# Two adaLN chunks of a decoder block moved from the projection stage to the last expert item

**Profile.** How to read it: one execution, slowest core, us unless ns; L and a number is a source line. 1 busy time by engine, 2 the same in 40 slices (tenths; PEclk the granted TensorE clock), 3 DMA queues, 4 the chain that set the end, 5 groups by cost and what they waited for, 6 DMA issues and landing times.

```text
span 1359.1 us, 20522 instructions
## 1 busy us (share of the span) xinstructions
PE 1236.6 (91%) x7543; PEld 539.8 (40%) x7544; DVE 362.0 (27%) x884; ACT 262.6 (19%) x623; POOL 28.4 (2%) x24
## 2 busy tenths in 40 slices
PE   4898999989999899988889998888899988889995
PEld 1775676744333333322233433222333322223431
DVE  2544577554121112111111112111112111112113
ACT  1534465342111111111111111111111111111111
POOL 0007000000000000000000000000000000000000
PEclk9899999998999999999999999999999999999998
DMA  9989734570799989999997999999979999998995
GB/s 333 356 310 347 279 126 142 190 247 1 291 409 410 372 332 410 410 409 410 410 410 276 410 410 409 410 410 409 399 301 410 410 410 409 409 410 308 411 409 221
DMA packets 138018, 470.43 MB, mean 346 GB/s; under 512 B 9021, under 2 KB 9610, under 8 KB 137866
## 3 DMA queue, kind: packets, MB, share of 16 engines
q1 hardware_dynamic: 137466, 468.41, 88.6%
q10 hardware_dynamic: 528, 1.70, 0.3%
HBM read 469.04 MB, written 1.05 MB: 346 GB/s over the span
## 4 chain that ended last, share of the span: by engine, by line
PE 45%; DMA 24%; SPq 24%; issue 3%; DVE 2%; ACT 1%; DVEq 0%; ACTq 0%
PE ps L884 25%; SPq L501 23%; DMA ring<-in_w_exp_dram 20%; PE pss L632 2%; PE pss L634 2%; PE pss L633 2%; PE pss L814 2%; DMA ring<-in_w_ada_dram 2%; PE ps L876 2%; DMA ring<-in_w_in_dram 1%; PE pss L917 1%; PE ps L632 1%; PE pss L601 1%; PE ps L633 1%; PE ps L634 1%
## 5 line engine op out<-in xcount | busy, mean ns | idle before, releaser
L884 PE MATMUL ps<-ring,xe 128*64 128x512 f32 x2368 | 546.6, 599 | 43.4 <-DMA ring<-in_w_exp_dram 40.7
L884 PEld LDWEIGHTS ps<-ring,xe 128*64 128x64 f32 x2368 | 159.5, 136 | 358.8 <-issue 233.0
L884 PE MATMUL ps<-ring,aT 128*64 128x512 f32 x1184 | 274.4, 598 | 25.4 <-DMA ring<-in_w_exp_dram 24.8
L1758 DVE TENSOR_SCALAR zg<-ps 128x256 f32<-128x256 f32 x74 | 31.4, 425 | 493.7 <-PE ps L884 493.7
L884 PEld LDWEIGHTS ps<-ring,aT 128*64 128x64 f32 x1184 | 79.7, 136 | 186.7 <-issue 143.9
L1253 ACT ACTIVATE sg<-zg 128x256 f32<-128x256 f32 x74 | 30.9, 417 | 443.6 <-DVE zg L1758 443.6
L1779 DVE SCALAR_TENSOR_TENSOR ye_lo<-ps,wslot,ye_hi 128x512 fp32r<-128x512 f32 x37 | 27.8, 751 | 320.8 <-ACT ye_hi L1278 320.8
L1052 ACT ACTIVATE aT<-ps 128x256 f32<-128x256 f32 x74 | 28.4, 384 | 282.5 <-PE ps L908 282.5
L1379 DVE TENSOR_TENSOR p_lo<-ring,p_hi 128x1024 fp32r<-128x1024 f32 x52 | 67.7, 1312 | 56.4 <-ACT p_hi L1052 54.2
L632 PE MATMUL pss<-p_hi,hT_hi 128*128 128x512 f32 x144 | 59.8, 415 | 8.4 <-DVE p_lo L1379 8.4
L1052 ACT ACTIVATE p_hi<-ring 128x1024 fp32r<-128x1024 f32 x52 | 54.3, 1059 | 58.6 <-PE pss L634 29.1
(11 more groups left out here) (270 smaller groups left out, 869.8 us busy)
## 6 DMA issues: line engine op xcount, KB each, us to landing
ring<-in_w_exp_dram SPq DMA_DIRECT2D x384, 1024.0 KB, 18.2
ring<-in_w_ada_dram SPq DMA_DIRECT2D x12, 2048.0 KB, 10.0
ring<-in_w_in_dram SPq DMA_DIRECT2D x11, 2048.0 KB, 11.7
ring<-in_w_proj_a_dram SPq DMA_DIRECT2D x2, 2048.0 KB, 8.7
ring<-in_w_out_dram SPq DMA_DIRECT2D x2, 2048.0 KB, 8.3
ring<-in_w_proj_b_dram SPq DMA_DIRECT2D x1, 2048.0 KB, 7.4
x<-in_x_dram SPq DMA_DIRECT2D x2, 512.0 KB, 10.1
gt<-in_b_ada_dram SPq DMA_DIRECT2D x2, 512.0 KB, 12.0
```

The costliest lines, as they stand in the source:

```text
L884: last = nc.tensor.matmul(bank(b)[tile * SLOTS:(tile + 1) * SLOTS, :], lhs, rhs[:, cols + tile * COLS:cols + (tile + 1) * COLS], start=sta ...
L1758: nc.vector.tensor_scalar(zg[:, :], z[:, 0:COLS:2], LIMIT, None, ALU.min).then_inc(gate_ready, 1)
```

**Timings so far.**

| what | value |
|---|---|
| median of three runs | 1363.32 us |
| the profiled execution | 1360.9 us, span 1359.1 us |
| TensorE busy | 1236.6 us (91%) |
| VectorE, ScalarE, GpSimd busy | 362.0, 262.6, 28.4 us |
| mean DMA rate, bytes | 346 GB/s, 470.43 MB |
| granted TensorE clock, mean | 0.986 |
| 102 to 136 us: TensorE busy, clock, DMA share | 30.07 us, 0.95, 0.99 |
| 306 to 340 us: TensorE busy, clock, DMA rate | 30.77 us, 0.83, 1 GB/s |
| SyncE's wait for the item tables (`items_ready`), ended at 328 us | 30.4 us |
| GpSimd: `b1_ready` signalled | 134.8 us |
| last item: first matmul | 1318.6 us |

**Computes.**

```python
mod = silu(c) @ w_ada + b_ada
sh1, sc1, gt1, sh2, sc2, gt2 = split(mod, 6)
h = rmsnorm(x, g_pre_mix) * (1 + sc1) + sh1
z = h @ w_in                                  # 1024 x 5632: q, k, v, u, gates
...                                           # differential attention, pooling
mixed = (gate_a * y_a + gate_b * y_b) @ w_out
x = x + gt1 * rmsnorm(mixed, g_post_mix)
h = rmsnorm(x, g_pre_ffn) * (1 + sc2) + sh2
for e in range(32):                           # top 4 of 32 experts for each token
    f += comb[:, e] * (clamped_swiglu(h @ w1[e] + b1[e]) @ w2[e] + b2[e])
x = x + gt2 * rmsnorm(f, g_post_ffn)
```

**Modification.** The two chunks `ADA_GATE2` leave `CHUNKS`; the other six are placed as 1, 1, 1, 1, 2 after w_in chunks 2 to 6, where there were 1, 1, 2, 2, 2. Their weights and the gain `g_post_ffn` are loaded into buffers of their own once `h2_ready` and `logits_done` are complete. Their modulation, copy, spread and use are put into the last item (`not ahead`), in banks 5 and 6.

```diff
-ADA_LATER = ADA_COLS2 + ADA_GATE1 + ADA_GATE2
+ADA_LATER = ADA_COLS2 + ADA_GATE1
-AFTER = {2: [0], 3: [1], 4: [2, 3], 5: [4, 5], 6: [6, 7]}
+AFTER = {2: [0], 3: [1], 4: [2], 5: [3], 6: [4, 5]}
...
+        gate_w = sb("gate_w", [P, 2, SLOT])
+        gpost2 = sb("gpost2", [P, D])
+        gate_row = sb("gate_row", [P, 2, COLS])
...
                 load_unit(0, j)
+            sp.wait_ge(h2_ready, 2 * NT)
+            sp.wait_ge(logits_done, NT)
+            for c in range(2):
+                sp.dma_start(gate_w[:, c, :].rearrange("p (k n) -> p k n", k=KD), source("ada", ADA_GATE2[c])
+                             ).then_inc(gate_loaded, 16)
+            sp.dma_start(gpost2[:, :], A["g_post_ffn"].broadcast_to((P, D))).then_inc(gate_loaded, 16)
             sp.wait_ge(items_ready, 1)
...
-            pe.wait_ge(later_used, Z_EARLY + 1)
+            pe.wait_ge(later_used, len(ADA_LATER))
...
-                half_product(2, at, 5, lambda kk: xe[:, kk, :], False, False)
+                half_product(2, at, 5, lambda kk: xe[:, kk, :], False, False,
+                             between=None if ahead else lambda i: spread_gate(1) if i == 0 else None)
...
+                if not ahead:
+                    pe.wait_ge(gate_used, 2)
                 half_product(4, at, 6, hidden, True, False)
...
+            def second_gate(c):
+                pe.wait_ge(gate_loaded, 16 * 3)
+                modulation(None, 5 + c, gate_w[:, c, :].rearrange("p (k n) -> p k n", k=KD)).then_inc(gate_made, 1)
+
+            def spread_gate(c):
+                pe.wait_ge(gate_copied, c + 1)
+                nc.tensor.matmul(bank(5 + c)[:, :], one_per_tile, gate_row[:, c, :], start=True, stop=True
+                                 ).then_inc(gate_spread, 1)
...
                 half_product(0, at, 4, lambda kk: xe[:, kk, :], False, False)
-                half_product(1, at, 4, lambda kk: xe[:, KH + kk, :], False, True)
+                if not ahead:
+                    pe.wait_ge(xe_ready, n + 1)
+                    second_gate(0)
+                half_product(1, at, 4, lambda kk: xe[:, KH + kk, :], False, True,
+                             between=None if ahead else lambda i: spread_gate(0) if i == 0 else None)
...
                 turn_selection(lambda tt, part: cp[:, tt, part, bass.ds(e, 1)])
+                if not ahead:
+                    second_gate(1)
+                    pe.wait_ge(gate_used, 1)
                 second_part_of_item(n, at, ahead)
...
-            for r, gain in enumerate(("g_post_mix", "g_post_ffn")):
-                act.dma_start(gpost[:, r, :], A[gain].broadcast_to((P, D))).then_inc(gpost_loaded, 16)
+            act.dma_start(gpost[:, 0, :], A["g_post_mix"].broadcast_to((P, D))).then_inc(gpost_loaded, 16)
...
+            def copy_gate(c):
+                act.wait_ge(gate_made, c + 1)
+                copy(gate_row[:, c, :], bank(5 + c)).then_inc(gate_copied, 1)
...
-            dve.wait_ge(gpost_loaded, 16 * 2)
+            dve.wait_ge(gpost_loaded, 16)
...
-                if i in (UNITS - 2, UNITS - 1):
-                    gain_gate(i - UNITS + 2)
+                if i == UNITS - 2:
+                    gain_gate(0)
...
+            def use_gate(c):
+                own = slice(c * COLS, (c + 1) * COLS)
+                dve.wait_ge(gate_spread, c + 1)
+                nc.vector.tensor_tensor(gt[:, 1, own], gt[:, 1, own], bank(5 + c), ALU.add).then_inc(gate_used, 1)
...
+                if not ahead:
+                    use_gate(1)
                 activate(1)
+                if not ahead:
+                    dve.wait_ge(gate_used, 2)
+                    nc.vector.tensor_tensor(gt[:, 1, :], gt[:, 1, :], gpost2[:, :], ALU.mult).then_inc(gate_used, 1)
```

More of the change, by code:

```diff
@@ L193, in block_kernel @@
         st = sb("st", [P, 16])
+        silu_rep = sb("silu_rep", [P, KD, P // TILES])
         root = sb("root", [P, 3, NT * H])
@@ L249, in block_kernel @@
             silu_c = pre("silu_c", [P, KD])
-            silu_rep = pre("silu_rep", [P, KD, P // TILES])
             mod = pre("mod", [P, 4, KD])
@@ L462, in block_kernel @@
         stored = sem("stored")
+        gate_loaded = sem("gate_loaded")
+        gate_made = sem("gate_made")
+        gate_copied = sem("gate_copied")
+        gate_spread = sem("gate_spread")
+        gate_used = sem("gate_used")
         block = ctx.enter_context(nc.Block())
@@ L602, in product, with modulation @@
                 return last
-            def modulation(n, b):
+            def modulation(n, b, weights=None):
+                if weights is None:
+                    weights = chunk(n)
                 for turn_ in range(KD // TILES):
@@ L609, in modulation @@
                         last = nc.tensor.matmul(bank(b)[tile * (P // TILES):(tile + 1) * (P // TILES), :],
-                                                silu_rep[:, k, :], chunk(n)[:, k, :],
+                                                silu_rep[:, k, :], weights[:, k, :],
                                                 start=(turn_ == 0), stop=(turn_ == KD // TILES - 1))
@@ L1263, in item @@
                     copy(combT[:, :], bank(1)[0:2 * E, 0:T]).then_inc(combT_ready, 1)
+                if not ahead:
+                    copy_gate(0)
                 sigmoid(0)
@@ L1269, in item @@
                 copy(selT[:, :], bank(7)[:, 0:T]).then_inc(sel_ready, 1)
+                if not ahead:
+                    copy_gate(1)
                 act.wait_ge(sel_ready, n + 1)
@@ L1407, in use_later @@
                 else:
-                    r, half = (0, b - ADA_GATE1[0]) if b in ADA_GATE1 else (1, b - ADA_GATE2[0])
-                    g = gt[:, r, half * COLS:(half + 1) * COLS]
+                    half = b - ADA_GATE1[0]
+                    g = gt[:, 0, half * COLS:(half + 1) * COLS]
                 nc.vector.tensor_tensor(g, src[:, :], g, ALU.add).then_inc(later_used, 1)
@@ L1486, in _ @@
                 last.then_inc(yT_ready, 1)
-            dve.wait_ge(later_used, Z_EARLY + 1)
-            dve.wait_ge(gpost_loaded, 16 * 2)
+            dve.wait_ge(later_used, len(ADA_LATER))
+            dve.wait_ge(gpost_loaded, 16)
             for i in range(UNITS + 1):
@@ L1506, in _ @@
                                         ).then_inc(o_normed, 1)
-            dve.wait_ge(gt_ready, 3)
+            dve.wait_ge(gt_ready, 2)
             dve.wait_ge(gates_copied, NT * (N_IN - Z_EARLY))
@@ L1766, in activate @@
                                                    ALU.add, ALU.mult).then_inc(a_ready, 1)
+                if not ahead:
+                    use_gate(0)
                 activate(0)
@@ L1786, in _ @@
             item(last_item, False)
+            dve.wait_ge(gate_used, 3)
             for tt in range(NT):
```

**Forecast.** The prediction took TensorE to bound the projection stage, except where w_in chunks came late, and the last item. A front gain of 11.7 us less 4.3 us at the end gave 7.4 us faster: 1356 us, between 1351.5 and 1361.5.

**Outcome.** New time over old: 0.9946, so faster.

| | before | after |
|---|---|---|
| median | 1363.32 us | 1356.42 us |
| lowest to highest (5 runs each) | 1360.25 to 1366.08 | 1353.72 to 1358.31 |
| ratio, 95% interval | | 0.9946 [0.9929, 0.9962] |
| the profiled execution, span | 1360.9, 1359.1 us | 1356.42, 1353.9 us |
| TensorE busy 102 to 136 us, its clock | 30.07 us, 0.95 | 34.00 us, 1.00 |

The change made the kernel 6.9 us faster, and the interval stays clear of 1. Total busy time of TensorE hardly moved (1236.6 to 1235.1 us): work was moved, not removed. The two profiled executions are only 5.2 us apart in span, less than the medians, as the one before was quick for its kernel (1360.9 us against the median of 1363.32).

What follows compares the result with a forecast made beforehand.

Steps and rivals of the forecast that it cites:

- The front gain of 11.7 us: Projection stage: 4.5 us wait, 2 us half-clock matmuls, 3.6 us modulations and 1.6 us spreads go, near 11.7 us.
- The idle time of 4.5 us at chunk 6: Projection stage: TensorE's wait at w_in chunk 6, about half of 8.4 us in three places, should vanish.
- About 2 us of half-clock matmuls behind the wait: Projection stage: the half-clock matmuls behind the wait at w_in chunk 6 should vanish with it, about 2 us.
- Two modulations, 3.6 us, and two spreads, 1.6 us: Work leaving the projection stage: modulations 3.61 us a pair; spreads 0.5 us busy each, nearer 0.9 with the delayed pass.
- The load of the gains moves with it: Attention stage: the gains' load it waited on, issued at 150.30, moves forward with the work and is one load shorter.
- The way named to a slower kernel: Front gain stops at ScalarE, waiting for GpSimd's b1 split before the gains' loads: 1366 us; chance of slower 0.06.
- The loads of the gate are free: The gate's 4.5 MB are read while the ring is full: free, some 11 us of a 30.4 us wait.
- The end costs 4.3 us: Last item, on TensorE: two modulations and two spreads add 5.4 us; with earlier waits absorbed it ends 4.3 us later.
- The sum, 11.7 - 4.3: Whole kernel: front gain less the last item's cost, 7.4 us faster net.

**Why the prediction was right.**

The kernel took 1356.42 us where 1356 was forecast, 6.9 us less than before where 7.4 was. The main cause: with a single adaLN chunk between w_in chunks 4, 5 and 6 in a ring of three slots, the load of chunk 6 is issued at 104.94 instead of 113.55 us, and TensorE, which had waited 3.38 us for that chunk and then run for 3 us at half its clock, no longer does. With everything else of the change kept and only the pairs put back, the kernel took 1362.59 us against 1357.61 on the same chip, so the order is worth 5.0 us. Not all of that is the load of chunk 6: this variant also has no modulation behind chunk 6, and a wait of 1.71 us for ScalarE's copy of `u` stood there, which neither of the other two kernels has. It took 0.9994 [0.9985, 1.0004] of the time of the kernel before, so with this placement the move of the gate's work brought about 2 us at most and perhaps nothing.

Below, the lead is how much earlier a mark of an expert item was reached than in the one trace of the kernel before, and the band products are the matmuls with the pooling bands, behind w_in chunk 6 and its modulations.

- **The front gain of 11.7 us**: the first item opened 11.34 us earlier in the first trace, and the leads in the first item were 9.35 to 11.83 us in four executions with this order. The mechanism held, with errors in the terms.
- **The idle time of 4.5 us at chunk 6** was the wrong wait. The forecast took about half of 8.4 us, as the longest of three waits. That one, 4.46 us, belongs to the first w_in chunk, and it stayed (5.45 us in the changed kernel). The ones that vanished are 3.38 us ahead of chunk 6 and 0.55 us ahead of chunk 5, 3.9 us together: the term came near its size by luck.
- **About 2 us of half-clock matmuls behind the wait**: chunk 6 took 16.27 us from its first pass to the modulation behind it, and takes 13.86 now. Of these 2.4 us one spread is 0.8 (as chunk 5 shows, 14.69 to 13.89), the clock 1.6.
- **Two modulations, 3.6 us, and two spreads, 1.6 us**: 3.6 and 1.6 measured. The forecast read 0.5 us as the busy time of a spread; that is one of its two passes, and the row of one spread shows both in 1.02 us. The 0.8 us used in the sum was right all the same. The terms give 3.9 + 1.6 + 3.6 + 1.6 = 10.7 us, and the band products came 10.73 us earlier.
- **The load of the gains moves with it**: it did and gave 0.6 us more, as VectorE, which had waited 2.47 us for it, now waits for TensorE instead. The way named to a slower kernel, that ScalarE must wait for GpSimd's split of b1 before it issues these loads, didn't come up: the split was done at 134.6 us, and ScalarE issued the loads from 138.28 on.
- **The loads of the gate are free**: not contradicted, and shown only within the noise. They were issued at 299.93, and the next expert load at 334.94. With the loads also left out, the kernel without the gate's work went from 1353.38 to 1352.26 us, which the intervals don't tell from nothing; the traces of the two ended 0.2 us apart.
- **The end costs 4.3 us**: the lead fell by 4.48 us within the last item in both traces of the changed kernel and in that with the pairs put back, by 0.15 us with the gate's work left out, and leaving it out saved 4.2 us of the time. Two sizes in it were off and made up for each other. From the start of product 0 to that of product 3 the last item took 6.3 us more (12.58 to 18.87), not 5.4: a spread took 1.05 us and not 0.9, and the products that are now interrupted run a little longer. From there to the copy `ye_hi` it took 1.8 us less (13.45 to 11.64), not 1.1, as three waits for weights (0.33, 0.54 and 0.28 us in their rows) were gone.
- **The sum, 11.7 - 4.3**, left out that the lead can shrink on the way. It was 11.20 us in the first item and 9.75 in the last but one, and in a second execution 9.35 and 9.64. Four executions with the new order had leads from 9.35 to 11.83 at the first item and from 9.13 to 9.75 before the last. They are all taken against one trace of the kernel before, so part of their common loss may be that execution's own luck. Why the leads draw together wasn't tried; what the traces show is that they change at items 4, 9, 18 and 27 and are flat between, each time where TensorE, after items without a wait, meets the weights again.

So the closeness is partly luck: the front term was 0.4 us too large, the lead shrank on the way by 1.45 us that the sum didn't have, and the two traces are 5.2 us of span apart (11.2 - 1.45 - 4.5) where the medians are 6.9.

The Trainium skill, page "TensorE: Matmul & The Clock Gate", section "Wait — 56ns, not 53.3ns?", gives the distance of back-to-back matmuls of 512 columns as 426.7 ns cold and 215.7 ns warm. The trace before agrees on the cold side (130.93 to 131.35 us, and 0.43 us between most neighbours, at a granted clock of 0.50) and is a little above on the warm side (0.23 us).

**What to carry to other kernels.**

In a ring of loads, ask of each load which earlier use frees its slot: two short users in a row ahead of a long one make the long one's load wait for the chunk before them, while one between each two long users let it start 8.6 us earlier here. Work that is moved off a stage bound by the compute engine isn't saved if it lands where that engine is busy again: with the pairs put back, 3.9 us won at the first expert item were 2.3 us at the last but one, the last item lost 4.5 us, and only the order made the change pay. When a group's idle time is used as a term, look up which of its waits stand where.

**What the runs showed of the hardware.**

Executions of one kernel differ early, by TensorE's clock: with means of 0.89 and 0.77 from 30 to 60 us, in which the same 16 small matmuls took 1.95 and 3.58 us, the changed kernel reached the band products at 137.99 and 139.87 us. Most of that was gone 1,000 us later (leads of 9.75 and 9.64 us), in a stage in which transfers ran at 410 GB/s for long stretches. So a difference between two traces at one early point isn't yet one of the kernels; the steps inside one item (4.48 us three times) were far steadier.

The Trainium skill, page "TensorEngine Tiling (Array Packing)", section "Key Properties", says that tiles work independently and that a change of tiling mode drains the engine. The trace fits the first: the 16 passes of a modulation, in four tiles of 32 columns, start within 1.86 us (1312.58 to 1314.44), 0.12 us each; those of an expert product, in two tiles of 64 columns, start 0.22 us apart (16 from 1309.05 to 1312.58), and the two of a spread, over the whole array, 0.43 us (117.28 and 117.71 in the kernel before). On the second it shows little: the pass behind a modulation starts 0.34 us before the next instead of 0.23, but behind four short matmuls over the whole array, where the mode stays, that distance is 0.31 us too (118.50 to 118.81).
